# Reordered weight chunks, a spread-out attention norm and a shorter channel norm in a two-block fp32 kernel

**Trace summary.** The page is one execution under the profiler, slowest core; times in us unless marked ns, Lnnn a source line. Parts: engine busy times, 40 slices in busy tenths (PEclk is TensorE's granted clock), DMA queues, the critical chain, the costliest instruction groups (busy, mean ns, idle before and its releaser), DMA issues.

```text
span 756.0 us, 9087 instructions
## 1 busy us (share of the span) xinstructions
PE 732.0 (97%) x3430; PEld 596.5 (79%) x3430; DVE 483.0 (64%) x664; ACT 397.1 (53%) x521; POOL 176.2 (23%) x124
## 2 busy tenths in 40 slices
PE   6989999999999999999999999999999999999998
PEld 5767777777877888888888888877778888888886
DVE  4697885999977656555556364677746655653541
ACT  5644667565486455444445354569846445543330
POOL 1279899896700003000000000150001000000000
PEclk9999999999999999999999999999999999999999
DMA  9865545354537555655664655634334555565640
GB/s 293 228 193 194 160 132 188 118 196 153 180 113 270 177 166 173 195 189 171 198 202 142 221 176 186 223 126 153 112 112 145 186 171 174 172 211 172 219 139 29
DMA packets 81899, 131.44 MB, mean 174 GB/s; under 512 B 3888, under 2 KB 34632, under 8 KB 81856
## 3 DMA queue, kind: packets, MB, share of 16 engines
q1 hardware_dynamic: 81200, 129.25, 52.7%
q0 software_dynamic: 576, 1.35, 0.9%
q10 hardware_dynamic: 80, 0.26, 0.1%
HBM read 129.60 MB, written 1.25 MB: 173 GB/s over the span
## 4 chain that ended last, share of the span: by engine, by line
PE 66%; DVE 12%; ACT 9%; POOL 6%; issue 4%; DMA 3%; SPq 0%; ACTq 0%; DVEq 0%; POOLq 0%
PE acc L1539 20%; PE acc L1541 20%; PE acc L1540 20%; DVE aux L913 5%; PE aux L1220 3%; ACT w_hi L560 3%; DMA raw<-w_in_dram 3%; POOL w_lo L545 2%; DVE w_lo L869 2%; POOL qk_r L450 2%; POOL qk_ss L462 1%; DVE gates L1050 1%; ACT conv L811 1%; DVE tok L924 0%; ACT junk L598 0%
## 5 line engine op out<-in xcount | busy, mean ns | idle before, releaser
L869 DVE TENSOR_TENSOR w_lo<-raw,w_hi 128x2048 fp32r<-128x2048 f32 x98 | 222.9, 2275 | 127.1 <-ACT w_hi L560 127.1
L560 ACT ACTIVATE w_hi<-raw 128x2048 fp32r<-128x2048 f32 (+1 forms) x119 | 225.7, 1900 | 141.3 <-PE acc L1541 130.7
L1539 PE MATMUL acc<-w_hi,h_hi 128*128 128x512 f32 x640 | 257.6, 402 | 5.3 <-DVE tok L924 3.2
L1541 PE MATMUL acc<-w_hi,h_lo 128*128 128x512 f32 x640 | 250.7, 392 | 0.0
L1540 PE MATMUL acc<-w_lo,h_hi 128*128 128x512 f32 x640 | 250.1, 391 | 0.0
L1539 PEld LDWEIGHTS acc<-w_hi,h_hi 128*128 128x128 f32 x640 | 121.1, 189 | 31.0 <-DVE tok L924 4.0
L1541 PEld LDWEIGHTS acc<-w_hi,h_lo 128*128 128x128 f32 x640 | 120.6, 188 | 26.3
L1540 PEld LDWEIGHTS acc<-w_lo,h_hi 128*128 128x128 f32 x640 | 120.9, 189 | 23.1
L545 POOL TENSOR_TENSOR w_lo<-raw,w_hi 128x2048 fp32r<-128x2048 f32 x21 | 97.7, 4656 | 2.0 <-ACT w_hi L560 2.0
L913 DVE SCALAR_TENSOR_TENSOR aux<-glu_t,vec_t,aux 128x256 f32<-128x256 f32 x232 | 94.3, 482 | 0.0
L450 POOL TENSOR_TENSOR rstd<-ms,nhalf 128x2 f32<-128x2 f32 x4 | 8.7, 2183 | 349.5 <-DVE ms L896 349.5
(11 more groups left out here) (218 smaller groups left out, 643.7 us busy)
## 6 DMA issues: line engine op xcount, KB each, us to landing
raw<-w_in_dram SPq DMA_DIRECT2D x30, 1024.0 KB, 5.2
raw<-w_down_dram SPq DMA_DIRECT2D x26, 1024.0 KB, 5.0
raw<-w_gate_up_dram SPq DMA_DIRECT2D x44, 512.0 KB, 4.8
raw<-w_up_dram SPq DMA_DIRECT2D x16, 1024.0 KB, 5.5
raw<-w_in_dram SPq DMA_DIRECT2D x16, 512.0 KB, 6.3
raw<-w_out_dram SPq DMA_DIRECT2D x8, 1024.0 KB, 5.0
raw<-w_proj_attn_dram SPq DMA_DIRECT2D x4, 1024.0 KB, 5.0
raw<-w_proj_conv_dram SPq DMA_DIRECT2D x4, 1024.0 KB, 5.2
```

Of the source, the lines that this page charges most:

```text
L560: nc.scalar.activation(w_hi[:, u % SPLIT, 0:nk, :], raw[:, u % RAW, 0:nk, :], ACT.Copy)\
L869: nc.vector.tensor_tensor(w_lo[:, u % SPLIT, 0:nk, :], raw[:, u % RAW, 0:nk, :], f(w_hi[:, u % SPLIT, 0:nk, :]), ALU.subtract).then_inc(w_ ...
L1539: nc.tensor.matmul(o, x_h, w_hi[:, slot, j, :], start=begin_, stop=False)
L1541: mm = nc.tensor.matmul(o, x_l, w_hi[:, slot, j, :], start=False, stop=end_)
```

**Starting point.**

| what | before |
|---|---|
| median time | 757.6 us |
| profiled execution, its time | 757.69 us |
| its span | 756.0 us |
| TensorE matmul (PE) busy | 732.0 us, 97% |
| VectorE (DVE) busy | 483.0 us, 64% |
| ScalarE (ACT) busy | 397.1 us, 53% |
| GpSimd (POOL) busy | 176.2 us, 23% |
| granted TensorE clock | 1.0 throughout |
| chain that ended last | PE 66%, DVE 12%, ACT 9%, POOL 6% |

**Task.**

```python
def first_block(x, ...):
    h = rms_norm(x, attn_norm_w)
    q, k, v, u, g = split(h @ w_in)           # 1024, 1024, 1024, 2048, 2048 columns
    q, k = rms_norm(q, q_norm_w), rms_norm(k, k_norm_w)   # per head and half
    a = diff_attention(q1, q2, k1, k2, v, lam, rel_bias)  # 8 heads, causal
    a = rms_norm(a, subln_w) * (1 - lam_init)
    y_a = a @ w_proj_attn
    c = causal_depthwise_conv(u_a * sigmoid(u_b), conv_w, conv_b)   # 31 taps
    c = silu(layer_norm(c, conv_ln_w, conv_ln_b))
    y_b = c @ w_proj_conv
    g_a, g_b = split(sigmoid(g + gate_b))
    x = x + (g_a * y_a + g_b * y_b) @ w_out
    h = rms_norm(x, ffn_norm_w)
    x = x + (silu(gate(h)) * up(h)) @ w_down
```

**Change tried.** The third glu chunk (u2) changes place with what was ahead of it, k1, so its convolution steps are there two steps earlier; attention pieces 8 to 15 start in steps 18 to 25 rather than 16 to 23; the convolution is dealt out more evenly. The root-mean-square scaling of the attention output is done in groups of 8, 4 and 4 pieces, not 8 and 8. Both channel sums of the layer norm are made with one matmul each, after adds on VectorE. The root of the channel variance is taken in step 28 and not 29, the first gate sigmoids in step 26 and not 28. Up to four convolution steps are done ahead of each q and k scaling.

```diff
@@ -64,7 +64,7 @@
     u = lambda i: ("u", i, w["w_in"], 3 * D + 256 * i, D, half, KT)
-    out = [u(0), q(0), k(0), u(1), v(0), q(1), k(1), u(2), v(1), u(3)]
+    out = [u(0), q(0), k(0), u(1), v(0), q(1), u(2), k(1), v(1), u(3)]
     out += [("g", i, w["w_in"], 5 * D + CW * i, None, half, KT) for i in range(4)]
@@ -122,7 +122,7 @@
 
-    ATT = [*range(8, 24)]
+    ATT = [*range(8, 16), *range(18, 26)]
     NA = 2 * H
@@ -133,7 +133,7 @@
     for s in range(NU + 1):
-        n = 11 if s < 9 else 8 if s < 17 else 13
+        n = 11 if s < 15 else 10 if s < 21 else 12
         pairs = sum(1 for i in range(4) if avail[i] <= s)
@@ -287,6 +287,7 @@
         conv_done, conv_added, sq_added = sem("conv_done"), sem("conv_added"), sem("sq_added")
+        sum_added = sem("sum_added")
         scored, biased, maxed, exped, summed, mixed = (sem("scored"), sem("biased"), sem("maxed"),
@@ -342,7 +343,7 @@
         SCORE_BANK, CONV_BANK = [0, 2], 1
-        A_BANK = [2, 2, 0, 3]
+        A_BANK = [2, 0, 0, 3]
 
@@ -364,7 +365,8 @@
         QK = [(ch[0], ch[1]) for ch in chunks if ch[0] in ("q", "k")]
-        a_steps = {24: (0,), 25: (1,), 28: (2, 3)}
+        a_steps = {26: (0, 1), 27: (2,), 29: (3,)}
+        A_GROUPS = [(19, 0, 8), (26, 8, 12), (28, 12, 16)]
 
@@ -488,19 +490,19 @@
                             qk_epsilon(2)
-                for g in range(2):
-                    if s == ATT[8 * g + 7] + 4 - g:
-                        heads = slice(8 * g, 8 * g + 8)
-                        pool.wait_ge(a_squared, 8 * g + 8)
-                        pool.wait_ge(a_eps, g + 1)
+                for j, (at_, n0, n1) in enumerate(A_GROUPS):
+                    if s == at_:
+                        heads = slice(n0, n1)
+                        pool.wait_ge(a_squared, n1)
+                        pool.wait_ge(a_eps, j + 1)
                         nc.gpsimd.tensor_tensor(a_ms[:, heads], a_ss[:, heads], a_e[:, heads], ALU.add).then_inc(a_mean, 1)
-                        power(a_r[:, heads], a_ms[:, heads], a_mean, g + 1, a_pow)
-                        pool.wait_ge(a_kept, 8 * g + 8)
-                        pool.wait_ge(a_pow, g + 1)
+                        power(a_r[:, heads], a_ms[:, heads], a_mean, j + 1, a_pow)
+                        pool.wait_ge(a_kept, n1)
+                        pool.wait_ge(a_pow, j + 1)
                         for qb in range(2):
-                            at_ = a_tok[:, qb, CW * g:CW * (g + 1)].rearrange("p (a b) -> p a b", b=P)
+                            cols = a_tok[:, qb, P * n0 // 2:P * n1 // 2].rearrange("p (a b) -> p a b", b=P)
                             rr = a_r[:, heads].rearrange("p (a b) -> p b a", b=2)[:, qb, :]
-                            nc.gpsimd.tensor_tensor(at_, at_, spread(rr, P), ALU.mult).then_inc(a_scaled, 1)
+                            nc.gpsimd.tensor_tensor(cols, cols, spread(rr, P), ALU.mult).then_inc(a_scaled, 1)
                 for pair in range(3):
@@ -662,7 +664,7 @@
                 for at_, pairs in a_steps.items():
-                    if s == at_ + 1:
+                    if s == at_ + 1 and at_ != LN + 2:
                         for g in pairs:
@@ -688,7 +690,7 @@
                             .then_inc(probs_kept, 1)
-                if (s < EARLY or s >= B) and s != LN + 3 and s not in NORMS and s + LEAD < NU:
+                if (s < EARLY or s >= B) and s not in NORMS and s + LEAD < NU:
                     split_high(s + LEAD)
@@ -772,10 +774,11 @@
                             .then_inc(a_kept, 1)
-                        if n % 8 == 7:
-                            act.wait_ge(exped, 2 * n + 2)
-                            nc.scalar.activation(a_e[:, n - 7:n + 1], st_sum[:, n - 7:n + 1, 0], ACT.Square,
-                                                 scale=EPS ** 0.5).then_inc(a_eps, 1)
+                        for _, n0, n1 in A_GROUPS:
+                            if n == n1 - 1:
+                                act.wait_ge(exped, 2 * n + 2)
+                                nc.scalar.activation(a_e[:, n0:n1], st_sum[:, n0:n1, 0], ACT.Square,
+                                                     scale=EPS ** 0.5).then_inc(a_eps, 1)
                 if s == end["pc", 1]:
@@ -794,18 +797,19 @@
 
-                if s in (LN + 1, LN + 4):
-                    for i in (0, 1) if s == LN + 1 else (2, 3):
+                if s in (ATT[-1] + 1, LN + 4):
+                    for i in (2, 3) if s == LN + 4 else (0, 1):
                         act.wait_ge(gate_kept, 2 * i + 2)
...
 
-                if s == LN + 2:
+                if s == LN + 1:
                     act.wait_ge(ln_var, 1)
                     nc.scalar.activation(ln_r[:, :], ln_r[:, :], ACT.Sqrt).then_inc(ln_sd, 1)
+
+                if s == LN + 2:
+                    pair_high(y_hi, 3, A_BANK[3], a_turned, 4, a_hi, gains[:, 0:1])
                     for hf in range(2):
-                        if hf:
-                            split_high(s + 1 + LEAD)
                         act.wait_ge(ln_y, hf + 1)
@@ -948,6 +952,17 @@
 
+            def ln_scale(hf):
+                ch = conv[:, 4 * hf:4 * hf + 4, :]
+                nc.vector.tensor_tensor(ch, ch, again(ln_r[:, :], 4), ALU.mult).then_inc(ln_y, 1)
+
+            def a_low(g):
+                dve.wait_ge(a_hi, g + 1)
+                nc.vector.scalar_tensor_tensor(
+                    out=y_lo[:, 2 * g:2 * g + 2, :], in0=aux[:, A_BANK[g], :].rearrange("p (a b) -> p a b", a=2),
+                    scalar=gains[:, 0:1], in1=f(y_hi[:, 2 * g:2 * g + 2, :]), op0=ALU.mult,
+                    op1=ALU.subtract).then_inc(a_lo, 1)
+
             dve.wait_ge(vec_ready, 1)
@@ -976,13 +991,12 @@
                 for at_, pairs in a_steps.items():
-                    if s == at_ + 1:
+                    if s == at_ + 1 and at_ != LN + 2:
                         for g in pairs:
-                            dve.wait_ge(a_hi, g + 1)
-                            nc.vector.scalar_tensor_tensor(
-                                out=y_lo[:, 2 * g:2 * g + 2, :], in0=aux[:, A_BANK[g], :].rearrange("p (a b) -> p a b", a=2),
-                                scalar=gains[:, 0:1], in1=f(y_hi[:, 2 * g:2 * g + 2, :]), op0=ALU.mult,
-                                op1=ALU.subtract).then_inc(a_lo, 1)
+                            a_low(g)
+                if s == LN + 2:
+                    a_low(3)
+                    ln_scale(1)
                 if s == end["pc", 0] + 1:
@@ -1083,14 +1097,27 @@
 
-                if s + LEAD < NU and s not in NORMS and s != LN + 3 and not on_pool(s + LEAD):
+                if s + LEAD < NU and s not in NORMS and not on_pool(s + LEAD):
                     split_low(s + LEAD)
+                ahead = 0
                 for kind, i in QK:
                     if i < 2 and s == end[kind, i] + 1:
+                        ahead = min(4, quota[s] - early)
+                        for _ in range(ahead):
+                            conv_step(taps_done)
+                            taps_done += 1
                         norm_qk(kind, i)
-                for _ in range(quota[s] - early):
+                for _ in range(quota[s] - early - ahead):
                     conv_step(taps_done)
                     taps_done += 1
+                if s == conv_last:
+                    dve.wait_ge(conv_added, 5)
+                    for n in range(2):
+                        dve.wait_ge(conv_done, CONV_OPS - 1 + n)
+                        if n:
+                            dve.wait_ge(sum_added, 1)
+                        nc.vector.tensor_tensor(conv_sum[:, :], conv_sum[:, :], conv[:, 6 + n, :], ALU.add)\
+                            .then_inc(sum_added, 1)
 
@@ -1126,22 +1153,21 @@
                         nc.vector.tensor_tensor(ch, ch, again(aux[:, 2, 0:S], 4), ALU.subtract).then_inc(ln_centered, 1)
+                    dve.wait_ge(ln_sq, 2)
+                    for n, k in enumerate((4, 2, 1)):
+                        if n:
+                            dve.wait_ge(sq_added, n)
+                        nc.vector.tensor_tensor(centered_sq[:, 0:k, :], centered_sq[:, 0:k, :], centered_sq[:, k:2 * k, :],
+                                                ALU.add).then_inc(sq_added, 1)
                 if s == LN + 1:
-                    dve.wait_ge(ln_sq, 2)
-                    nc.vector.tensor_tensor(centered_sq[:, 0:4, :], centered_sq[:, 0:4, :], centered_sq[:, 4:8, :], ALU.add)\
-                        .then_inc(sq_added, 1)
-                if s == LN + 2:
                     dve.wait_ge(ln_sum, 2)
...
                     dve.wait_ge(ln_rec, 1)
+                    ln_scale(0)
+                if s == LN + 2:
                     for hf in range(2):
-                        ch = conv[:, 4 * hf:4 * hf + 4, :]
-                        nc.vector.tensor_tensor(ch, ch, again(ln_r[:, :], 4), ALU.mult).then_inc(ln_y, 1)
-                    for hf in range(2):
-                        if hf:
```

(18 more changed lines are left out.)

**Outcome.** The kernel needs nearly the same time, 0.3% less.

The changed kernel takes 756.5 us (median of 20 executions, 755.21 to 758.32). The kernel before, run beside it, takes 759.32 us (20 executions, 756.88 to 760.62); the 757.6 us it was known by were its first three. The ratio is 0.997, with a 95% interval of 0.9962 to 0.9978: 2.3 us faster by the ratio, 2.8 us by the medians. Forecast were 5.1 us.

A forecast was written before the change was run, and what follows sets the result against it. TensorE was taken to bound the kernel where the change acts, with short gaps released by the vector engines. Terms 2.5 + 0.8 + 0.8 + 2.0 - 1.0 gave about 5.1 us off 757.6, so 752.5 us, range 749.0 to 756.5.

The forecast's parts named there:

- TensorE's wait of 3.0 us for the first q scaling: Before unit 6: the 3.0 us wait stays, since GpSimd's power sets it and not VectorE; no saving counted.
- The channel sums: Layer norm's channel sums: two matmuls in place of seven save about 2.5 us, all on TensorE's own path.
- The late convolution: Between 140 and 200 us: earlier third glu chunk and flatter dealing save about 2 of 2.9 us that TensorE lacks.
- Channel norm: Second sum's 0.84 us wait goes, and most of the 1.1 us before the conv projection; 0.8 us counted for each.
- New waits: About 1 us lost: low part of last attention pair, needed by unit 30, comes late; third weight split queues behind silu.
- The way to the other side: Units 30 and 32 held some 4 us each, q, k and glu steps late: about 759.5 us; slower by over 0.2%: 0.06.

**Why the prediction was wrong in its size.**

**Main cause: the convolution steps ahead of the first q scaling cost some 1.6 us that the forecast put at nothing.** The forecast was 5.1 us saved; measured were 2.3 us by the ratio. The changed kernel took 0.997 of the kernel before. With these steps taken out of it, it took 0.9949; with them kept at every scaling but the first q, also 0.9949; with eight in place of four, 1.0007. The kernel before with nothing but them took 1.0023. In the traces, unit 6 (the matmuls that need the accumulator which the first q scaling reads) started at 51.4 to 52.0 us in the five kernels with no steps put there, at 53.3 and 54.0 us in the two with four, and at 55.0 us with eight.

The step of the prediction that failed was that TensorE's wait of 3.0 us for the first q scaling stays, since GpSimd's power sets it and not VectorE. In the kernel before, the power on GpSimd, which makes the factors of the scaling (46.53, 2.93 us), ended at 49.46 and eleven convolution steps on VectorE (45.86, 4.40 us) at 50.26, and the scaling followed at once. So GpSimd was done first by 0.8 us, VectorE's queue set the start, and each step put in between was paid by TensorE. The row of the waits that was cited for it names VectorE's scaling as the releaser and says nothing of what the scaling waited for; for that, the end of the power has to be held against the end of the work queued before the scaling.

**The clock made the wait dearer.** In the profiled execution of the changed kernel TensorE waited 5.6 us. The granted clock fell to 0.50 near 53.0 us, 4.6 us into the wait, and the 12 matmuls behind it took 5.28 us, against 2.90 us at 1.00. How much of the 1.6 us is the clock and how much the later start was not separated. The Trainium skill, in "TensorE: Matmul & The Clock Gate", section "Why this matters for your kernels", advises to keep idle gaps out from between matmul bursts, since TensorE then falls back to its slower clock. The traces agree: in the profiled executions of the changed kernel and of all six kernels tried beside it the clock fell in this place. They also say that the steps are not needed for it. With none ahead it fell after a wait of 1.9 us, when TensorE was at work again, and in the profiled execution of before it did not fall after 3.0 us.

**The channel sums: right on TensorE, mis-sized in the end.** Forecast were 2.5 us for five matmuls less. The sums went from 1.56 and 1.99 to 0.6 us each, which is about 2.4 us of matmul time. With the old sums put back the kernel was 1.3 us slower by the ratios, and the two traces differ by only 0.3 us from the last attention piece to the turning of the mixed branches (38.20 us from 207.00 to 245.20, and 38.48 us from 207.18 to 245.66). So 0.3 to 1.3 us were kept. Of the rest, 0.9 us became a longer wait for ScalarE, 1.76 against 0.89 us, in front of the last attention piece. The two ratios are 0.9966 and 0.9949 with intervals that overlap, so the 1.3 us are rough. The forecast held that these matmuls lay wholly on TensorE's own path; this term of the sum came out 1.2 to 2.2 us short.

**The late convolution: right in kind, its size left open.** Two us were expected of the earlier third glu chunk and the flatter dealing. The 1.29 and 1.61 us that TensorE lacked in the two stretches, where VectorE was busy for 19.35 and 19.93 of 20 us, are both gone. With the old order, dealing and attention starts put back the kernel was 3.9 us slower by the ratios (3.1 us in the traces). But that kernel kept the attention norm's new steps, and TensorE waited 3.2 us in it for the low part of the attention output, of which the kernel before has 0.5 us. So not all of the 3.9 us is shown to be worth of the order.

**Channel norm.** The wait of 0.84 us in front of the second sum went as forecast, and that before the conv projection fell from 1.1 to 0.4 us. Neither was tried alone.

**New waits: right in kind, too small, and in another place.** One us was set down, for the low part of the last attention pair and the third weight split, ahead of units 30 and 32. The new wait was 1.8 us at the last attention piece, and 0.9 us of it are those that the short sums freed. In the profiled executions, attention two steps later meets the squares of the channel norm on ScalarE. With the old order this wait is gone; the attention starts were not tried alone. The way to the other side, units 30 and 32 held for some 4 us each, did not come: between 60 and 258 us no wait of TensorE is longer than 1.8 us.

**The sum again**, from the runs: without the steps ahead the change brings 3.9 us (1 - 0.9949, of 758.67), with them 2.3 us (1 - 0.997, of 759.32). The missing 2.8 us of the 5.1 forecast are thus 1.6 us for the steps and some 1.2 us that the late part fell short. The traces agree with the second: from the middle of unit 6 to that of unit 36 the kernel without the steps ahead takes 198.42 us and the kernel before 202.55 us, 4.1 us less; TensorE has 2.2 us less to do (194.02 against 196.22 us busy) and is idle 1.9 us less (4.40 against 6.33 us), where 2.5 and 2.6 us were forecast. The parts can't be priced one by one: put back singly, the old sums cost 1.3 and the old order 3.9 us, together more than the 3.9 us of the whole. The time itself, 756.5 us, stands at the upper end of the range of 749.0 to 756.5 us also because the kernel before took 759.32 us in the longer series and not 757.6 us.

**What to carry to other kernels.**

Before putting independent work ahead of an instruction "because it waits anyway", compare the end of what it waits for with the end of the work queued in front of it: here the queue in front was already the later of the two by 0.8 us, so four steps of 0.4 us went straight into the wait of the bounding engine. To see it in a trace, take the start of the work that waits and not the length of the wait: without the steps the wait was anything from 1.8 to 4.8 us, while unit 6 started within 0.6 us. Work taken from that engine counts only as far as the next thing that other engines must deliver to it is ready as much sooner; here 2.4 us of matmuls gave 0.3 to 1.3 us. The local shortenings gave nothing that shows while VectorE's load stayed as it was (ratio 1.0001); with a late producer moved forward and the load dealt out flatter the same kernel took 0.9949.

**What the runs showed of the hardware.**

One profiled execution can miss a slow stretch of the clock that most executions seem to have. Of 37 executions of the kernel before that ran beside its variants, 32 had a mean granted clock below 1.000. The five at 1.000 took 756.73 to 757.46 us, against medians of 758.67 and 758.98 us in the two series. The profiled execution of before, at 1.0, was one of the rare ones, so its trace showed none of this cost. Where in the kernel the clock fell in the others no trace of the kernel before shows; in the traces of all seven other kernels it fell in unit 6 or in the wait ahead of it.

GpSimd was held up while VectorE subtracted weights. Timeline of the kernel with the seven-matmul sums, and then the same GpSimd instruction in the kernel with the short sums, where no subtraction ran beside it:

```profile
209.34 2.29 DVE L873 TENSOR_TENSOR w_lo<-raw,w_hi 128x2048 fp32r<-128x2048 f32 x1
209.49 2.19 POOL L498 TENSOR_TENSOR a_ms<-a_ss,a_e 128x4 f32<-128x4 f32 x1 [8.81 <-ACT a_e L780]
```

```profile
209.31 0.20 POOL L498 TENSOR_TENSOR a_ms<-a_ss,a_e 128x4 f32<-128x4 f32 x1 [8.81 <-ACT a_e L780]
```

An add on 4 columns took 2.19 us, up to the end of the subtraction, and 0.20 us without one. VectorE was not idle beside the short one either, but its instruction there read the accumulator. The Trainium skill, in "GPSIMD Engine Reference", section "Key points", says that GpSimd shares its SBUF interfaces with VectorE and contends with some of its instructions, those with two SBUF inputs among them; this pair of rows agrees.
